# A two-layer decoder trunk on one core: VectorE's order in an attention round, and where eight projection pieces run

## The diff under test

In each round the coefficients ("K") and the SiLU multiply ("SG") move behind the minima of both score steps, except in round 1 (SG, K) and round 11 (K), where the coefficients come first of all. GpSimd's part of a K step is cut in two: the write to DRAM ("K"), and the spreading read ("KR"); where two groups' coefficients come together, both writes stand ahead of both reads. In rounds 4, 6 and 8 the second group that ends is combined one round later than before. In the first layer, round 3 gets eight pieces in place of four, round 10 two in place of four, and four are left after the last round in place of six.

```diff
-PIECES = ((8, 8) + (4,) * 8 + (2, 0), (8, 8, 8) + (4,) * 9)
+PIECES = ((8, 8, 8) + (4,) * 6 + (2, 2, 0), (8, 8, 8) + (4,) * 9)
+LATE_O = (4, 6, 8)
...
+    def spread(groups):
+
+        add(*(("K", *group) for group in groups), *(("KR", *group) for group in groups))
+
+    owed = [[], []]
...
-                add(*(("O", *group) for group in ended(n - 1)))
-                if n == 1:
-                    add(*(("K", *group) for group in COEFS_AT[n]))
+                if n in (1, len(SETS) - 1):
+                    spread(COEFS_AT[n])
+                add(*(("O", *group) for group in owed[0]))
+                owed = [owed[1]]
+                second = ended(n)[1:] if n in LATE_O else []
+                owed += [[group for group in ended(n) if group not in second], second]
+                owed[0] = owed[0] + owed[1]
+                owed = [owed[0], owed[2]]
...
                 add(*tanhs)
                 if n < len(SETS) and SETS[n][0] in FAR:
                     add(("D", SETS[n][0]))
-                if n > 1:
-                    add(*(("K", *group) for group in COEFS_AT.get(n, ())))
-                add(*silus)
-                tanhs, silus = [], []
+                if n == 1:
+                    add(*silus)
+                    silus = []
+                tanhs = []
...
             add(("S", b), ("MX", b, 0), ("MX", b, 1), exps(a, 0), exps(a, 1), exps(b, 0))
+            add(*silus)
+            if 1 < n < len(SETS) - 1:
+                spread(COEFS_AT.get(n, ()))
+            silus = []
             late = exps(b, 1)
...
                     pool.dma_start(coef_rows[b].rearrange("h (a q) -> a h q", a=4), coef_t[:, b, :]).then_inc(coef_out[b], 16)
+                elif kind == "KR":
+                    _, l, i, b = st
+                    n = plan.coef_no[(l, i, b)]
                     if i >= 1:
                         pool.wait_ge(o_done, group_no[(l, i - 1, b)] + 1)
```

## What the kernel has to compute

```python
z = h @ w_in
y_lru = rg_lru(causal_depthwise_conv(u_lru, conv_w, conv_b), wa, ba, wi, bi, lam)
o_cmp, p_cmp = cmp_attention(q, compress(...kc...), compress(...vc...))
o_slc = slc_attention(q_rot, rope(ks), vs, idx, ok)   # with 8 blocks and top 16: plain causal
o_win = win_attention(q_rot, rope(kw), vw)            # window 512 = sequence: plain causal
y_nsa = gates[..., 0:1] * o_cmp + gates[..., 1:2] * o_slc + gates[..., 2:3] * o_win
y = concatenate([y_lru * silu(g_lru), y_nsa * silu(g_nsa)])
return x + y @ w_out
```

## Baseline

| | before |
|---|---|
| time, median of 3 (528.68 to 534.31) | 528.92 us |
| profiled execution: its own time, its span | 529.5 us, 527.8 us |
| TensorE busy | 511.1 us, 97% |
| VectorE busy | 376.4 us, 71% |
| ScalarE busy | 297.0 us, 56% |
| GpSimd busy | 79.2 us, 15% |

### Its profile

How to read it: one execution, slowest core, us unless ns; L and a number is a source line. 1 busy time by engine, 2 the same in 40 slices (tenths; PEclk the granted TensorE clock), 3 DMA queues, 4 the chain that set the end, 5 groups by cost and what they waited for, 6 DMA issues and landing times.

```text
span 527.8 us, 8335 instructions
## 1 busy us (share of the span) xinstructions
PE 511.1 (97%) x2959; PEld 385.4 (73%) x2959; DVE 376.4 (71%) x622; ACT 297.0 (56%) x601; POOL 79.2 (15%) x141
## 2 busy tenths in 40 slices
PE   8999999999998999999999999999999899999995
PEld 7777877787775766666888687778787577676784
DVE  3686996689877687864756669668987688788432
ACT  5757636625755655663633685536365576567433
POOL 5101100121030211101440100011201122010100
PEclk9999999999999999999999999999999999999998
DMA  9878466266323434332323654934443333422014
GB/s 266 204 210 212 101 160 123 67 127 146 92 76 86 107 86 103 87 77 60 81 80 90 177 154 121 189 99 100 88 114 122 91 99 89 90 60 57 28 42 119
DMA packets 104473, 59.11 MB, mean 112 GB/s; under 512 B 43040, under 2 KB 101552, under 8 KB 104432
## 3 DMA queue, kind: packets, MB, share of 16 engines
q1 hardware_dynamic: 99232, 49.63, 37.6%
q0 software_dynamic: 3584, 7.63, 5.9%
q10 hardware_dynamic: 1616, 1.32, 0.8%
HBM read 48.31 MB, written 2.36 MB: 96 GB/s over the span
## 4 chain that ended last, share of the span: by engine, by line
PE 71%; DVE 14%; issue 4%; SPq 4%; DMA 3%; ACT 2%; POOL 1%; POOLq 0%; DVEq 0%; ACTq 0%
PE z_ps L1641 12%; PE z_ps L1643 11%; PE z_ps L1642 11%; PE o_ps L1776 4%; PE t_ps L1744 4%; PE o_ps L1641 3%; PE s_ps L1721 3%; PE o_ps L1643 3%; PE o_ps L1642 3%; PE z_ps L1721 3%; PE a_ps L1776 2%; DVE w_lo L1242 2%; DVE probs L1413 2%; DVE E L1291 1%; DMA swp<-E 1%
## 5 line engine op out<-in xcount | busy, mean ns | idle before, releaser
L1641 PE MATMUL z_ps<-h_hi,w_hi 128*128 128x512 f32 x248 | 100.6, 406 | 3.7 <-DVE E L1291 3.7
L1643 PE MATMUL z_ps<-h_hi,w_lo 128*128 128x512 f32 x248 | 96.9, 391 | 0.0
L1642 PE MATMUL z_ps<-h_lo,w_hi 128*128 128x512 f32 x248 | 96.7, 390 | 0.0
L1001 ACT ACTIVATE w_hi<-stage 128x1024 fp32r<-128x1024 f32 x54 | 57.2, 1059 | 52.1 <-PE z_ps L1643 27.9
L1242 DVE TENSOR_TENSOR w_lo<-stage,w_hi 128x1024 fp32r<-128x1024 f32 x54 | 65.8, 1219 | 7.4 <-ACT w_hi L1001 6.8
L1187 ACT ACTIVATE probsT<-t_ps 128x512 f32<-128x512 f32 (+1 forms) x62 | 37.0, 596 | 43.4 <-PE t_ps L1744 35.0
L1641 PEld LDWEIGHTS z_ps<-h_hi,w_hi 128*128 128x128 f32 x248 | 46.6, 188 | 18.1 <-issue 7.5
L1643 PEld LDWEIGHTS z_ps<-h_hi,w_lo 128*128 128x128 f32 x248 | 46.6, 188 | 10.2
L1642 PEld LDWEIGHTS z_ps<-h_lo,w_hi 128*128 128x128 f32 x248 | 46.7, 188 | 8.7 <-issue 0.2
L965 POOL DMA_DIRECT2D swp<-E x48 | 24.1, 508 | 176.5 <-DVE E L1288 102.8
L1179 ACT ACTIVATE probs<-s_ps,mn 128x128 f32<-128x128 f32 (+3 forms) x64 | 33.1, 526 | 21.6 <-DVE mn L1529 21.4
(11 more groups left out here) (272 smaller groups left out, 1058.4 us busy)
## 6 DMA issues: line engine op xcount, KB each, us to landing
stage<-in_w_in SPq DMA_DIRECT2D x27, 512.0 KB, 4.6
stage<-in_w_in SPq DMA_DIRECT2D x34, 256.0 KB, 3.9
probsT<-swp SPq DMA_DIRECT2D x72, 64.0 KB, 2.1
stage<-in_cmp_k_w SPq DMA_DIRECT2D x8, 512.0 KB, 4.0
stage<-in_cmp_v_w SPq DMA_DIRECT2D x8, 512.0 KB, 4.3
stage<-in_w_out SPq DMA_DIRECT2D x8, 512.0 KB, 3.5
stage<-in_w_out SPq DMA_DIRECT2D x16, 256.0 KB, 4.1
swp<-E POOLq DMA_DIRECT2D x48, 64.0 KB, 2.3
```

The source lines that it names most:

```text
L1001: act.activation(split_into(n)[0], stage_of(key), ACT.Copy).then_inc(hi_split, 1)
L1641: pe.matmul(bank, w_hi[:, slot, at:at + P], x_hi, start=first, stop=False)
L1642: pe.matmul(bank, w_hi[:, slot, at:at + P], x_lo, start=False, stop=False)
L1643: ins = pe.matmul(bank, w_lo[:, slot, at:at + P], x_hi, start=False, stop=last)
```

## A guess before measuring

TensorE was taken to set the end, so only its idle time could be won: 2.2, 0.6 and about 1.3 us, 4.1 in all, less 0.5 lost at the first layer's end. 528.9 - 4.1 + 0.5 = 525.3 us, range 523.2 to 528.4.

## Measured

The edit cost 1.9% of the run time.

The changed kernel took 539.62 us (median; 538.56 to 541.59) against 528.83 us before: ratio 1.0194, 95% interval 1.0159 to 1.0230. It is slower: these medians differ by 10.8 us, and the ratio, which is not the quotient of these two medians alone, stands for about 10.3. The profiled execution took 541.59 us, with a span of 539.9 us, the longest of the four; it serves to show where the time goes, and the medians say how much.

What follows compares the result with a forecast made beforehand.

Steps and rivals of the forecast that it cites:

- the SiLU multiply, the coefficients and one combine leave the way of the minima: Rounds 2 and 3, VectorE: these operations no longer precede the minima; with the earlier spread, about 2.2 of 2.7 us goes.
- the eviction that was to come earlier: First layer, VectorE's eviction at 166.07 that frees the projection bank; TensorE waits on such evictions 3.7 us in four places.
- late coefficients: Rounds 5 to 9: coefficients landing after their combine is due, hold-ups of some 0.7 us reaching TensorE; part of the 531 case.
- the second spread: First layer, rounds 2 and 3: spread coefficients for the second combine, where VectorE idled 4.72 us, land about 4 us earlier.
- The gain: Whole kernel: 528.9 - 4.1 + 0.5 = 525.3 us; chance 0.83 of ending within 1%, 0.13 faster by over 1%.
- rounds 2 and 3 of the first layer: Stretch 143 to 171: about 2.2 of TensorE's 2.7 us idle time goes.
- round 5: First layer's attention, stretch 179 to 192: TensorE's 0.6 us of idle time goes.
- the second layer's rounds 2 and 3: Stretch 418 to 430: about 1.3 of TensorE's 1.4 us idle time goes.
- The end of the first layer: Stretch 229 to 247, 2.3 us idle: TensorE's wait behind the chain from coefficients to low half grows by about 0.5 us.
- the moved pieces: End of first layer: four pieces left for round 3, two from behind the last round, which had covered 1.4 us.
- the saving of about 0.9 us: End of first layer: last coefficients start ahead of the combine (two operations of 0.69), saving about 0.9 us.

## Review

### Why the prediction was wrong: the multiply was put ahead of its tanh

The main cause is one line of the change. The SiLU multiply on VectorE was moved into the round in which its projection ends, while the tanh that it reads was left on ScalarE in the round after. VectorE's wait on that tanh, six times in the two layers and 26.6 us in all, held up everything behind it. With the multiply alone put back, the kernel took 524.77 us (ratio 0.9922 to the kernel before) instead of 539.62 (1.0194); with the multiply left in its new place and only the tanh moved forward, it took 524.77 us too. With the multiply alone moved in the kernel before, it took 544.55 us against 529.33. The cause is shown from both sides.

The wait blocked more than the multiply. While VectorE stood still for 7.14 us in round 1 of the changed kernel, the weight split behind it was held up until 161.73 us; with the multiply put back that split starts as soon as the minima end, at 153.98. The Trainium skill, "Perfetto Trace Analysis", section "Tensor Engine Instruction (MATMUL, LD_WEIGHTS)", says that the queues of ScalarE, VectorE and GpSimd are strict FIFO. The trace agrees: in those 7.14 us no other VectorE instruction ran.

Point by point:

- **The step that failed** is "the SiLU multiply, the coefficients and one combine leave the way of the minima"; a wait of the multiply on ScalarE had no term in the sum, and it came to 26.6 us of VectorE's time. The prediction took it that the multiply moved later, behind the next minima. In the step list it moved the other way: `close()`, which queues tanh and multiply of a projection that has just ended, stands ahead of the second score step's minima, so this multiply goes out in the same round, where before it went out in the next. Reading `tanhs` and `silus` side by side would have shown that only one of the two lists is now flushed there.
- The first consequence that was missed: the combines, the transpose and the minima of round 2 all came behind the 7.14 us, so the eviction that was to come earlier came 1.1 us later (at 167.21 us of the span against 166.07).
- The second: in round 3 the coefficients stand behind the third late multiply, 2.7 us. Their spread then landed after their combine was due: VectorE waited 3.3 and 4.5 us for it. With those coefficients alone put back to the second transpose, the kernel took 534.88 us (ratio 1.0109), so about 4.5 us, give or take some 2, of the 14.4 us that separate 1.0194 from 0.9922 went this way. The prediction named late coefficients as its way to lose, with 531 us, but for another reason and in other rounds.
- **What held.** Sending both coefficient rows before either is read back was to bring the second spread 4 us earlier; with the multiply put back the second combine starts at 156.69 in place of 161.94 us, 4.3 us earlier once the 0.9 us are taken off by which the score step of round 1 began earlier (149.60 against 150.51). The gain was to be 3.6 us, to 525.3; with the multiply put back or with the tanh moved it is 0.8%, some 4 us, at 524.77. With the multiply put back, TensorE's idle time on evictions falls from 3.7 to 1.2 us. By stretch, rounds 2 and 3 of the first layer lose 2.2 us of idle time (2.2 were forecast), round 5 loses its 0.6 (0.6), and the second layer's rounds 2 and 3 lose 1.0 (1.3). No part of this gain shows for the multiply's own place: the time is the same whether it is in the way of the minima (put back) or out of it (tanh moved).
- **The end of the first layer** was to cost 0.5 us more through the moved pieces. With the multiply put back, TensorE waits there 1.60 us for a transfer and 0.82 us for the low half, 2.4 us, against 2.3 us before; with the old pieces per round as well, it waits 1.5 us (0.49 and 0.97). So the saving of about 0.9 us came (2.3 to 1.5), and the moved pieces cost 1.0 us where 1.4 were forecast. In the time this does not show: 524.15 and 524.77 us agree within their intervals. So this term was too small to matter.

What stays open is how the remaining loss, with the coefficients put back, divides among the single waits, since all have the late multiply ahead of them. Nor is it fully shown why the moved pieces are worth 3 us beside the late multiply (542.80 us with the old pieces, 539.62 with the new) and nothing without it. One part is seen in the profiles: with the old pieces the granted clock fell at two places in the first layer's attention, with the new at one, by estimate 2.9 against 1.7 us (1 minus the clock, times TensorE's busy time, from the rows of the last section); those two profiled executions are 1.2 us apart. Over each kernel's four executions the mean granted clock was 0.992 to 0.993 with the old pieces and 0.991 to 0.998 with the new. That more matmuls in round 3 fill VectorE's waits is only an argument.

### What to carry to other kernels

When an instruction is moved on one engine, look up the place of its producer on the other engine's list, in the same unit of the schedule (here the round): on an engine that works in order, a consumer issued a round ahead of its producer turns into a wait that everything behind it pays. A list flushed in one place and its twin flushed in another is the sign to look for in a diff. And read the largest new wait of the side engine first: "VectorE on silu_g, 26.6 us" said it all, while TensorE's own waits were spread over many names, none above 3.5 us in total.

### What the runs showed of the hardware

Longer waits had a second price in some executions, a lower granted clock. In the changed kernel's profile TensorE stood idle for 1.93 us at the end of the first layer, the last part of a stretch (236 to 239.3) in which it was busy for 1.4 of 3.3 us. Then the granted clock fell, so that the sixteen products behind it took 3.30 us:

```profile
239.33 3.30 PE L1794 MATMUL a_ps<-probsT,v_sb 128*64 128x256 f32 x16 [1.93 <-DMA probsT<-swp]
```

Busy time by stretch around it (from:to, length, busy time of TensorE, its loads, VectorE, ScalarE and GpSimd, granted clock, DMA share, GB/s):

```profile
236.00:239.30 3.30, 1.40 (x10) 1.00 (x8) 1.98 (x6) 2.15 (x6) 0.72 (x1) 1.00 0.18 41
239.30:243.00 3.70, 3.67 (x18) 2.00 (x19) 0.48 (x1) 0.00 (x0) 1.23 (x2) 0.56 0.14 38
243.00:245.00 2.00, 2.00 (x18) 1.77 (x18) 0.00 (x0) 1.46 (x4) 0.00 (x0) 0.95 0.19 70
```

A mean of 0.56 over 3.7 us means that most of it ran at the lower level, 1.2 GHz. The same sixteen products took 1.95 us in the kernel before and with the multiply put back, where the waits ahead of them were 0.96 and 1.60 us:

```profile
234.03 1.95 PE L1776 MATMUL a_ps<-probsT,v_sb 128*64 128x256 f32 x16 [0.96 <-DMA probsT<-swp]
231.75 1.95 PE L1790 MATMUL a_ps<-probsT,v_sb 128*64 128x256 f32 x16 [1.60 <-DMA probsT<-swp]
```

The loss is about 1.4 us in that execution. With the multiply alone moved, the stretch 190 to 200 us shows a granted clock of 0.83, with TensorE busy for 6.2 of 10 us and one wait of 2.96 us in it; the clock fell again in the second layer, to 0.56 at 432 to 435 us. With the late multiply and the old pieces per round, the clock is 0.82 at 165 to 168 us and 0.61 at 168 to 171, with TensorE busy for 2.2 and 3.0 us, behind a stretch (162 to 165) in which it was busy for 1.6 of 3 us; and it is 0.56 at 195 to 198, with TensorE busy throughout, behind a wait of 2.96 us. With the multiply put back, and with the tanh moved, it is 1.00 through both attentions.

The length of one wait did not decide it. With the tanh moved, TensorE waited 2.11 us at the end of the first layer, in a stretch in which it was busy for 2.1 of 4.2 us, and the clock stayed at 1.00. A wait of 1.75 us in round 2 of the first layer was followed by the fall at 165 to 171 us with the old pieces, and by none in the changed kernel, where the clock of 142 to 170 us is 1.00.
